# A gate vector spread over all rows: through memory, or by matmuls with diagonals

### What does this kernel compute?

```python
mod = c_act @ w_mod[l] + b_mod[l]
sh1, sc1, g1, sh2, sc2, g2, sh3, sc3, g3 = jnp.split(mod, N_MOD, axis=-1)
h = modulate(rms_norm(x, norm_ffn1[l]), sh1, sc1)
x = x + FFN_RES_WEIGHT * g1[:, None, :] * swiglu(h, ffn1_gate[l], ffn1_up[l], ffn1_down[l])
h = modulate(rms_norm(x, norm_mix[l]), sh2, sc2)
x = x + g2[:, None, :] * token_mixing(h, w_in[l], q_norm[l], kv_norm[l], w_uq[l], w_ukv[l],
                                      sinks[l], w_o[l], rel_bias)
h = modulate(rms_norm(x, norm_ffn2[l]), sh3, sc3)
x = x + FFN_RES_WEIGHT * g3[:, None, :] * swiglu(h, ffn2_gate[l], ffn2_up[l], ffn2_down[l])
return rms_norm(x, norm_final)
```

### What was edited?

The mixer's gate goes through device memory. `gate_dram` is a new [1, 1024] tensor. A semaphore says when `gate_v[:, 1, :]` is there; ScalarE issues its store after the first FFN's last step and ahead of the mixer's norm; GpSimd issues the read back into all 128 rows of `gate2_b`, once the norm has let go of the memory under that tile. The diagonals, the spread and the copies of this gate, and the wait for the copies, are gone; those of `g3` stay, as the only ones.

```diff
+        gate_dram = nc.dram_tensor("gate_dram", [1, D], F32)
...
+        gate2_ready = sem("gate2_ready")
+        gate2_saved = sem("gate2_saved")
...
             pool.dma_start(bias[:], bass.AP(line_dram, P - 1, [[SWA_HEADS * LINE - 1, P], [LINE, SWA_HEADS],
                                                                [1, 2 * P]])).then_inc(bias_landed, 16)
 
+            pool.wait_ge(n_lo, NORM_AT[1] + NH2 * KC)
+            pool.wait_ge(gate2_saved, 16)
+            pool.dma_start(gate2_b[:], gate_dram.ap().broadcast_to([P, D])).then_inc(gate2_done, 16)
+
             pool.wait_ge(rope_ready, 1)
...
                 pe.wait_ge(pt_act, u + 1)
                 pe.wait_ge(pt_dve, u + 1)
-                if u == 0:
-
-                    pe.wait_ge(gate2_done, 2)
                 if u >= 2:
...
                     if u == 2:
                         pe.wait_ge(c_tok_done, 2)
-                        spread_gate(6, 0)
                     turn(u - 2)
...
             pe.wait_ge(exp_done, NU)
-            spread_gate(0, 1)
+            spread_gate(0, 0)
             turn_normed()
...
                 copy_latent(1)
                 exps(1)
-                copy_gate(gate2_b, 6, 0, gate2_done)
                 for u in range(2, NU):
...
-                copy_gate(gate3_b, 0, 1, gate3_done)
+                copy_gate(gate3_b, 0, 0, gate3_done)
...
             for i in range(PLAIN, ITERS):
                 seven_step(i)
+            act.wait_ge(gate2_ready, 1)
+            act.dma_start(gate_dram.ap().rearrange("one (c p) -> p (one c)", p=P), gate_v[:, 1, :],
+                          allow_slow_non_contiguous=True).then_inc(gate2_saved, 16)
             mixer_norm()
...
                     step(dve.tensor_scalar(gate_v[:, s, :], mod[:, c0 + 2 * KC:c0 + 3 * KC], 1.0 if s == 1 else 0.5,
-                                           None, ALU.mult))
+                                           None, ALU.mult), gate2_ready if s == 1 else dve_stepped)
...
                 latent(1)
-                gate_diagonals(1, 0)
                 maxima(1)
...
-                gate_diagonals(2, 1)
+                gate_diagonals(2, 0)
...
-                dve.wait_ge(gate2_done, 2)
+                dve.wait_ge(gate2_done, 16)
                 dve.wait_ge(x_tok_done, 2)
                 residual(x2, gate2_b, x_tok, mixed, x2_done)
                 token_sums(1, x2_squared, x2_summed)
-                dve.wait_ge(gate_spread, 2)
+                dve.wait_ge(gate_spread, 1)
```

### What does the profiler show before the change?

How to read it: one execution, slowest core, us unless ns; L and a number is a source line. 1 busy time by engine, 2 the same in 40 slices (tenths; PEclk the granted TensorE clock), 3 DMA queues, 4 the chain that set the end, 5 groups by cost and what they waited for, 6 DMA issues and landing times.

```text
span 932.7 us, 10692 instructions; the slowest of 8 cores (926.2 to 932.7 us)
## 1 busy us (share of the span) xinstructions
PE 898.2 (96%) x3964; PEld 720.5 (77%) x3964; DVE 691.0 (74%) x960; ACT 372.7 (40%) x592; POOL 157.4 (17%) x114
## 2 busy tenths in 40 slices
PE   4899999999999999999999999999999989999995
PEld 1587888888888888888888888888887775678884
DVE  4799935778776786775867868678677877379975
ACT  4424034251432423314334142241445445378873
POOL 0000056221211222112121121212216200000000
PEclk9999999999999999999999999999999999999998
DMA  8885611130341422404234033241332529449991
GB/s 258 260 259 159 136 46 46 45 101 36 114 136 66 160 69 92 157 25 175 72 113 159 23 138 110 91 161 43 113 112 93 179 86 304 152 135 330 330 328 50
DMA packets 34168, 127.32 MB, mean 137 GB/s; under 512 B 4114, under 2 KB 4290, under 8 KB 33604
## 3 DMA queue, kind: packets, MB, share of 16 engines
q1 hardware_dynamic: 33524, 123.48, 40.2%
q0 software_dynamic: 592, 3.16, 1.7%
HBM read 126.09 MB, written 2.11 MB: 137 GB/s over the span
## 4 chain that ended last, share of the span: by engine, by line
PE 82%; DVE 6%; DMA 5%; ACT 2%; issue 2%; POOL 2%; SPq 1%; DVEq 0%; ACTq 0%; POOLq 0%
PE ps L775 23%; PE ps L777 23%; PE ps L776 23%; PE ps L1229 4%; PE ps L1246 2%; DMA raw_h<-wstream_in 2%; POOL acc L701 2%; DMA x<-xT_in 1%; PE ps L1159 1%; PE ps L782 1%; DVE w_lo L2252 1%; PE ps L1088 1%; PE ps L1091 1%; DMA late_raw<-w_modT_in 1%; PE ps L815 1%
## 5 line engine op out<-in xcount | busy, mean ns | idle before, releaser
L1976 DVE SCALAR_TENSOR_TENSOR x<-ps,gate_v,x 128x512 f32<-128x512 f32 x176 | 129.1, 747 | 41.8 <-PE ps L777 40.9
L1345 ACT ACTIVATE op_hi<-s_sums 128x512 fp32r<-128x512 f32 x72 | 44.5, 629 | 202.4 <-PE ps L777 91.4
L775 PE MATMUL ps<-u_lo,op_hi 128*128 128x512 f32 x288 | 113.2, 393 | 0.0
L777 PE MATMUL ps<-u_hi,op_hi 128*128 128x512 f32 x288 | 112.8, 392 | 0.0
L776 PE MATMUL ps<-u_hi,op_lo 128*128 128x512 f32 x288 | 112.6, 391 | 0.0
L775 PE MATMUL ps<-h_lo,op_hi 128*128 128x512 f32 x288 | 112.1, 389 | 0.4 <-DVE op_lo L1838 0.4
L777 PE MATMUL ps<-h_hi,op_hi 128*128 128x512 f32 x288 | 112.0, 389 | 0.0
L776 PE MATMUL ps<-h_hi,op_lo 128*128 128x512 f32 x288 | 112.0, 389 | 0.0
L1838 DVE TENSOR_TENSOR op_lo<-s_sums,op_hi 128x512 fp32r<-128x512 f32 x72 | 58.6, 825 | 48.3 <-ACT op_hi L1345 48.3
L1838 DVE TENSOR_TENSOR op_lo<-w_raw,op_hi 128x512 fp32r<-128x512 f32 x90 | 72.6, 809 | 18.9 <-ACT op_hi L1345 17.7
L775 PE MATMUL ps<-t_lo,op_hi 128*128 128x512 f32 x216 | 84.1, 389 | 0.0
(11 more groups left out here) (270 smaller groups left out, 1795.7 us busy)
## 6 DMA issues: line engine op xcount, KB each, us to landing
w_raw<-wstream_in SPq DMA_DIRECT2D x89, 512.0 KB, 5.4
late_raw<-w_modT_in SPq DMA_DIRECT2D x48, 512.0 KB, 3.4
raw_h<-wstream_in SPq DMA_DIRECT2D x45, 512.0 KB, 15.6
mod_raw<-w_modT_in SPq DMA_DIRECT2D x24, 512.0 KB, 6.2
x<-xT_in SPq DMA_DIRECT2D x8, 512.0 KB, 9.5
raw_x<-wstream_in SPq DMA_DIRECT2D x8, 512.0 KB, 16.0
wo_hi<-wo_in SPq DMA_DIRECT2D x1, 3072.0 KB, 13.8
line_dram<-one_line_dram POOLq DMA_DIRECT2D x1, 1536.0 KB, 15.2
```

What stands on the lines that cost most here:

```text
L775: pe.matmul(psum, wh, al, start=start, stop=False, **group)
L777: return pe.matmul(psum, wh, ah, start=False, stop=stop, **group)
L1345: act.activation(op_hi[:, m % RING, :], op_source(i, m), ACT.Copy).then_inc(hi_split, 1)
L1976: dve.scalar_tensor_tensor(out=x[:, d, half(h)], in0=ps[:, y_bank(i, n), :], scalar=gate_v[:, 0, d:d + 1], in1=x[:, d, half(h)], op0=ALU.m ...
```

### How fast was the old version?

| | |
|---|---|
| time, median of 3 (lowest to highest) | 932.14 us (929.9 to 933.13) |
| profiled execution, its own time | 934.46 us |
| its span, slowest core (the 8 cores) | 932.7 us (926.2 to 932.7) |
| PE busy | 898.2 us, 96% of the span |
| DVE busy | 691.0 us, 74% |
| ACT busy | 372.7 us, 40% |
| POOL busy | 157.4 us, 17% |
| chain that ended last | PE 82%, DVE 6%, DMA 5%, ACT 2%, issue 2%, POOL 2% |
| granted TensorE clock, mean of each core | 0.988 to 0.996 |

### What was expected?

TensorE was taken to bound the early attention: 1.77 us of spreading matmuls less a 0.16 us wait saves 1.6 us; less 0.1 us for the second FFN and added transfers, -1.5 us, 932.1 to 930.6 us, range 928.4 to 933.4 us.

### Did it help?

The kernel now needs 0.96% more time.

| | before | after |
|---|---|---|
| time, median | 932.79 us | 941.38 us |
| ratio after / before, 95% interval | | 1.0096 (1.0079 to 1.0113) |
| span of the profiled execution, slowest core | 932.7 us (core 2) | 940.5 us (core 1) |
| median span of the 8 profiled cores | 928.2 us | 937.0 us |
| PE busy, slowest core | 898.2 us | 897.7 us |

The change makes the kernel 0.96% slower; the prediction was 930.6 us, in a range of 928.4 to 933.4 us. In the experiments the throttle held one die or more back in nearly every execution, so they are compared by the median span of the cores with a mean granted clock of 0.98 or more, beside such cores of the kernel before on the same chip, and the device time is given too where all 8 cores were at 0.98 or more (in the two profiled executions above all 8 are, and over the six executions of the change that median is 936.4 us).

The account below looks back on a forecast made before the run.

Parts of the forecast that it names:

- the added transfers: Gate's store and 512 KB read back: an issue shorter than ScalarE's idle time costs nothing; 0.1 us covers them and the tail.
- the tail: Second FFN: chain passes a 19.76 us weight transfer, issued earlier too; 0.1 us off for loss there and added transfers.
- idle 1.42 us: ScalarE between its last u_hi and the mixer norm's first square: a store issue shorter than this costs nothing.
- the 752 us of the forecast: Read back of the gate, 512 KB: starts near 752 us and is wanted at 819 us.
- The way to slower that it named: Issuing many small pieces holds ScalarE 6 us, 4.6 us come in, 935.2 us; slower by over 0.3% had 0.11.
- The saving in the attention: Early attention, gate's spread: four TensorE matmuls of 1.77 us go, less a 0.16 us wait, saving 1.6 us.
- a wait of 0.16 us for VectorE: Early attention: TensorE, free at 778.17 us, waits for the first unit's last normalisation, ending at 778.33 us.
- the 1.5 us of the forecast: Whole kernel: the forecast's summed saving, -1.5 us, from 932.1 to 930.6 us.

### Why was the prediction wrong?

**The main cause.** ScalarE stores the gate as 1,024 pieces of 4 bytes that fill 4 KB of memory without a gap, and for some 20 us the weight loads, which are on another queue, hardly move. SyncE issues such a load 5 us behind the store. It lands after 16.7 to 20.7 us, where the slowest load of this stretch took 3.6 to 5.3. On the slowest core ScalarE waits 11.3 us for it and 3.8 us for a later load, TensorE runs dry, and the mixer's norm and projections take 11.1 us more. With this store alone added to the kernel before, the median span of the cores with a mean granted clock of 0.98 or more went from 927.2 to 936.0 us. With the whole change but the store's pieces 256 bytes apart (and another tensor of 512 KB read back) it was 926.1 us, and with the same bytes in 128 pieces of 32 it was 926.0 us.

**The step that failed** is that the added transfers cost nothing but the time of their issue, with 0.1 us taken off the saving for them and for the tail together. The prediction asked how long the issuing engine is held (0.39 us, within its idle 1.42 us, as forecast), and whether the read back comes in time (issued at 769 us it landed 5.0 us later, and its first use is at 828.6; the 752 us of the forecast was read too early, as the last step of the norm that it waits for ends at 758.3 us in the kernel before, and 10 us came in). It did not ask what else is in flight. A term for the store's effect on the loads behind it was missing; it measures +8.8 us with the store alone added.

**The way to slower that it named** was that the issue would hold ScalarE for 6 us, for 935.2 us in all. The right operation was suspected, on the wrong engine: the issue was short, and the damage came through a load on SyncE's queue.

**The saving in the attention came nearly as forecast.** It was put at 1.6 us: 1.77 us of spreading matmuls less a wait of 0.16 us for VectorE. The chain shows 20.85 us before and 19.53 us after for this part (core 2 and core 1), 1.3 us saved; the wait was 0.27 us, and the eight turns behind it took 1.06 us where they took 0.87. VectorE's work did come 1.1 us earlier without the diagonals. With the harmless forms of the store (pieces of 4 bytes with gaps, or of 32 bytes) the kernel is 0.8 to 1.2 us faster than before, near the 1.5 us of the forecast, so the saving is carried to the end. None of these forms brings the gate back as the residual needs it, so they show what the store costs and not a finished kernel.

**Why is the store so costly?** Not for the number of its pieces: 1,024 pieces 256 bytes apart leave the loads at 3.7 to 5.4 us, and 512 pieces side by side leave them at 14.0 to 17.3 us. Not for being a store at this place: 128 pieces of 32 bytes leave them at 3.8 to 4.9 us. It is that small pieces lie against one another. A gap of 4 bytes between them brings the longest load to 5.2 to 6.3 us, in the same order as the change. The order counts too: with each partition's 8 pieces side by side the load takes 10.6 to 15.7 us without a gap (from another source tile), and 7.0 to 8.8 us with one. Which unit of memory the pieces share, and why the better order without a gap is the worse one with it, stays open.

**Would the number of pieces have given it?** The table of rules in "DMA: Bandwidth & Descriptors" of the Trainium skill (section Rules for kernel authors) has it that a last dimension that is not contiguous becomes one descriptor for each element. The trace agrees: 1,040 packets on the store's queue, 1,024 of data and 16 that signal. The same page of the Trainium skill, in Why small descriptors are slow (HBM only), puts the cost of small pieces down to a fixed overhead for each. By that rule 1,024 pieces cost the same wherever they lie; the runs differ (926.1 us with the pieces 256 bytes apart, 1.1 us under the kernel before, and 936.0 us for the store without gaps, 8.8 us over it), and the measurement decides.

**How it reaches the loads.** After the change the load's first packets come 4.4 us behind its issue (1.0 us before), and those that start from 703 to 706 us take 2.4 us each on average, where before they take 0.2 us (core 1 after, core 2 before). The trace has the store's 1,024 packets within 1 us, at 691.3 to 692.1 us, and none of it behind that; what goes on until 712 us is seen only by the loads. The Trainium skill's page "DMA: Bandwidth & Descriptors" says, for transfers between cores (section Back-pressure in remote DMA), that stalled writes stall the other queues of their engine too. This store goes to device memory, but the trace looks alike: the store's own packets long over, and another queue's ten times longer. That its writes are what is still under way is an inference; no packet shows it.

### What carries over to other kernels?

A transfer's price is not only its issue and its bytes: list the transfers that are issued behind it (here in the next 20 us), and ask which engine waits for them. When a vector that lies across the partitions is stored, the layout decides: the same 1,024 values cost 8.8 us in small pieces without a gap, and nothing as each partition's contiguous run of 32 bytes or with gaps between the pieces. But whoever reads them then has to undo the order or skip the gaps. No run here did that, and with pieces of 4 bytes the read may cost more than the 1.2 us that there is to win; measure it first. A packet count and a busy share near zero for a queue, as here, do not clear it; look at the landing times of the other queue.

### What did the hardware show that was not expected?

- A store of 1,024 pieces of 4 bytes without a gap slows another queue's packets until some 20 us behind it, while its own packets read 7 ns each in the trace.
- The hold hardly depends on the number of pieces at one density: 20.5 to 24.4 us for 1,024, 18.1 to 22.2 us for 512.
- A gap of 4 bytes is enough to bring the longest load from 16.7 to 20.7 us down to 5.2 to 6.3 us.
- With the gap the order in which neighbouring pieces come from different partitions is the better one (5.2 to 6.3 against 7.0 to 8.8 us for the order by partition), without it the worse (16.7 to 20.7 against 10.6 to 15.7 us).
- A late load is not paid in full. In one execution, with the pieces in the order by partition and no gap, two cores whose longest load took 10.7 and 10.6 us have spans of 932.4 and 934.0 us, no more than the 934.2 us of the kernel before on that chip; two with 15.2 and 15.7 us have 939.8 and 943.6 us.
